# Layer 0 attention of a two-layer decoder: high and low halves stacked over 128 rows and columns, projections between the head steps

## Chip, cores and metric

One core of a Trainium2 chip (trn2) runs the whole program. The metric is device microseconds from launch to finish, the median of several runs, beside the same number for the kernel before.

## What is computed

The reference is a decoder trunk of two layers on 512 tokens of width 1024, in float32. Only layer 0's mixer is touched by the change:

```python
def _even_mixer(h, w_in, b_f, sinks, w_out, rel_bias):
    proj = h @ w_in                                   # 1024 -> 2312
    qa, ka, va, fa, qb, kb, vb = _split(proj, EVEN_SIZES)
    log_f = jax.nn.log_sigmoid(fa + b_f)
    F = jnp.cumsum(log_f, axis=1)
    out_a = _blocked_causal_attn(qa, ka, va, F)       # 8 heads of 64, bias F[t]-F[s]
    out_b = _swa_with_sinks(qb, kb, vb, sinks, rel_bias[:, :8])   # 8 heads, window 128, 2 kv heads
    return jnp.concatenate([out_a, out_b], axis=-1) @ w_out
```

Then come a squared-ReLU MLP, layer 1 (a sparse attention C and a latent attention D, with its own MLP) and a last norm; the change does not alter them.

## The kernel before, in words

All activations lie transposed, features on the 128 partitions and the 512 tokens along the columns. To keep float32 accuracy at the matmul's shorter type, each operand is split into a high half (the value rounded) and a low half (the rest), and one product is three matmuls into the same bank: high by high, low by high and high by low (`product`, L571 to L575). Weights come in "slabs" of 1024 x 128: SP loads one into `raw` (L480), ACT rounds it into `wh` (`split`, L954), POOL takes the rest into `wl` (L1287), and PE runs 24 matmuls over it. There are two `raw`, `wh` and `wl` slots, so a slab is split while the one before is multiplied. Layer 0 has 19 input slabs and 8 output slabs.

Every engine has its own instruction queue in the written order, and waits on counting semaphores; an instruction that waits holds all that stands behind it on its engine.

The order in layer 0 is: PE runs the input slabs one after another (forget gate `fa` first, then `ka`, `qa`, `va`, `kb`, `vb`, `qb`). After each slab DVE takes it out of its bank (`take_slab`, L1455), ACT writes the high half and DVE the low half (`projected`, L954 and L1414). The forget gate's logarithm and running sum are made between, on ACT (L1041, L1043) and DVE (L1526 to L1540), and POOL multiplies the result into one row set per head (L1312). Behind the last slabs come 16 head steps (8 heads A, then 8 heads B). In step s PE computes the scores of head s+2, the values of head s, and transposes the probabilities of head s+1. A head A has four score blocks, each a gate matmul of 128 rows (L691), three matmuls of 64 rows (L573 to L575, called from the score code) and the causal mask (L694). DVE finds the row maxima (L1588), ACT exponentiates (L1132), DVE divides (L1607), PE transposes (L742), ACT and DVE split the transposed probabilities (`probT_h`, `probT_l`), PE multiplies them with the values, three matmuls for each of four parts, and ACT and DVE split the output into `xh` and `xl`. The output projection then runs its 8 slabs; its first 7 row tiles are put ahead of the last head's values so that they cover the wait for it.

The head step on PE before, as it is written:

```python
if first <= s + 2 < last:
    scores(s + 2)
if first <= s:
    values(s)
if first <= s + 1 < last:
    turn_probs(s + 1)
```

## Time and profile before

| what | value |
|---|---|
| timed runs, median of 3 | 1320.89 us (1316.92, 1320.89, 1330.01) |
| profiled execution | span 1328.7 us from first to last instruction; the page gives no other time for it |
| PE busy | 1278.8 us, 96% of the span |
| DVE, ACT, POOL busy | 703.6, 489.5, 511.8 us |
| input slabs of layer 0 on PE | 16.3 to 139.9 us |
| its 16 head steps | 139.9 to 253 us |
| its output projection | 253 to 298.7 us |

The profile is one execution. Its durations are those of single instructions; a matmul's end is modelled and its successor starts before that, so the cost of a matmul in a stream is the distance from its start to the next start, not its listed duration. An engine's idle time counts only where PE, which sets the end nearly everywhere, waits for it.

### The profile page before, as it was taken

How to read it: one execution, taken by the hardware profiler on the slowest of the kernel's cores; microseconds unless marked ns; L12 is line 12 of the kernel's file. 1: busy time of each engine (PE TensorE's matmuls, PEld its weight loads, DVE VectorE, ACT ScalarE, POOL GpSimd, SP SyncE). 2: the span in 40 equal slices, each digit the busy share in tenths (PEclk: the TensorE clock that was granted, in tenths of full speed). 3: DMA queues.
4: the chain of work that ended last, by engine and by line, in shares of the span. 5: the costliest groups of instructions: out<-in, count | busy, mean ns of one | idle time of the engine just before them, and what ended most of it. 6: DMA issues, size and time to landing. Idle time of an engine off the chain costs nothing.

```text
span 1328.7 us, 16277 instructions
## 1 busy us (share of the span) xinstructions
PE 1278.8 (96%) x5905; PEld 1034.2 (78%) x5905; DVE 703.6 (53%) x1068; ACT 489.5 (37%) x884; POOL 511.8 (39%) x257
## 2 busy tenths in 40 slices
PE   6999899999999999999999899899999999999997
PEld 4788678787888888888777578677878888888886
DVE  5743576566426235155556889465664262351554
ACT  5423455433223223134334268453432232221332
POOL 1445321044444444445522355110444444444441
PEclk8999799999999999999879979799999999999998
DMA  5333000133333333333321100000333333333332
GB/s 147 82 95 92 19 17 17 41 98 93 95 95 96 97 97 104 97 95 95 79 64 48 48 17 25 17 25 1 97 93 95 95 96 97 100 103 95 95 95 79
DMA packets 188955, 100.84 MB, mean 76 GB/s; under 512 B 8710, under 2 KB 186161, under 8 KB 188898
## 3 DMA queue, kind: packets, MB, share of 16 engines
q1 hardware_dynamic: 188754, 100.02, 26.5%
q8 instruction: 35, 0.57, 0.2%
q14 instruction: 22, 0.18, 0.0%
q10 hardware_dynamic: 144, 0.07, 0.0%
HBM read 97.91 MB, written 2.16 MB: 75 GB/s over the span
## 4 chain that ended last, share of the span: by engine, by line
PE 83%; DVE 10%; ACT 3%; issue 2%; POOL 1%; DMA 1%; SPq 0%; ACTq 0%; DVEq 0%; POOLq 0%
PE bank L573 26%; PE bank L575 25%; PE bank L574 25%; PE bank L742 2%; DVE probs L1607 2%; DVE score L1666 2%; DVE best L1662 1%; DVE sqsum L1462 1%; ACT probs L1132 1%; PE bank L702 1%; DVE probT_l L1414 1%; PE bank L675 1%; PE bank L612 1%; PE bank L691 1%; DMA raw<-in_w_in_e 0%
## 5 line engine op out<-in xcount | busy, mean ns | idle before, releaser
L1287 POOL TENSOR_TENSOR wl<-raw,wh 128x1024 fp32r<-128x1024 f32 (+1 forms) x174 | 423.3, 2433 | 615.5 <-ACT wh L954 615.5
L573 PE MATMUL bank<-ur,wh 128*128 128x512 f32 x1024 | 399.3, 390 | 0.0
L574 PE MATMUL bank<-ur,wh 128*128 128x512 f32 x1024 | 398.4, 389 | 0.0
L575 PE MATMUL bank<-ur,wl 128*128 128x512 f32 x1024 | 398.4, 389 | 0.0
L954 ACT ACTIVATE wh<-raw 128x1024 fp32r<-128x1024 f32 (+1 forms) x174 | 183.7, 1056 | 581.0 <-PE bank L575 579.3
L574 PEld LDWEIGHTS bank<-ur,wh 128*128 128x128 f32 x1024 | 192.2, 188 | 40.5 <-issue 0.5
L573 PEld LDWEIGHTS bank<-ur,wh 128*128 128x128 f32 x1024 | 192.2, 188 | 40.4 <-issue 0.5
L575 PEld LDWEIGHTS bank<-ur,wl 128*128 128x128 f32 x1024 | 192.2, 188 | 39.7
L1561 DVE TENSOR_TENSOR xT<-bank,xT 128x512 f32<-128x512 f32 x64 | 44.2, 691 | 226.7 <-PE bank L575 226.7
L573 PE MATMUL bank<-xh,wh 128*128 128x512 f32 (+1 forms) x368 | 150.8, 410 | 7.9 <-DVE xl L1468 4.6
L1414 DVE TENSOR_TENSOR ur<-sq,ur 128x512 fp32r<-128x512 f32 x64 | 129.1, 2017 | 44.8 <-ACT ur L954 44.8
L574 PE MATMUL bank<-xl,wh 128*128 128x512 f32 (+1 forms) x368 | 147.0, 400 | 0.0
L575 PE MATMUL bank<-xh,wl 128*128 128x512 f32 (+1 forms) x368 | 146.9, 399 | 0.0
L573 PEld LDWEIGHTS bank<-xh,wh 128*128 128x128 f32 (+1 forms) x368 | 70.0, 190 | 29.9 <-issue 13.8
L1552 DVE TENSOR_TENSOR tbuf<-bank,rstd 128x512 f32<-128x512 f32 x64 | 44.2, 691 | 92.1 <-PE bank L575 91.7
L1132 ACT ACTIVATE probs<-bank,negmax 128x256 f32<-128x256 f32 (+5 forms) x128 | 63.8, 506 | 76.0 <-DVE negmax L1588 75.9
L575 PEld LDWEIGHTS bank<-xh,wl 128*128 128x128 f32 (+1 forms) x368 | 70.2, 191 | 16.8 <-issue 1.2
L574 PEld LDWEIGHTS bank<-xl,wh 128*128 128x128 f32 (+1 forms) x368 | 70.1, 190 | 15.9 <-issue 1.6
L1462 DVE TENSOR_TENSOR sqsum<-sqsum,sq 128x512 f32<-128x512 f32 x36 | 66.1, 1836 | 24.6 <-ACT sq L979 22.8
L1588 DVE TENSOR_REDUCE negmax<-bank 128x1 f32<-128x256 f32 (+5 forms) x128 | 55.2, 461 | 44.5 <-PE bank L575 28.1
L573 PE MATMUL bank<-ur 128*128 128x512 f32 (+10 forms) x116 | 52.5, 453 | 8.1 <-DVE tbuf L1656 5.2
L1414 DVE TENSOR_TENSOR probT_l<-bank,probT_h 128x512 fp32r<-128x512 f32 (+1 forms) x88 | 48.3, 598 | 16.0 <-ACT probT_h L954 15.6
(192 smaller groups left out, 1448.4 us busy)
## 6 DMA issues: line engine op xcount, KB each, us to landing
raw<-in_w_mlp SPq DMA_DIRECT2D x128, 512.0 KB, 3.9
raw<-in_w_in_e SPq DMA_DIRECT2D x18, 512.0 KB, 3.8
raw<-in_w_in_o SPq DMA_DIRECT2D x10, 512.0 KB, 3.8
raw<-in_w_out_e SPq DMA_DIRECT2D x8, 512.0 KB, 3.9
raw<-in_w_out_o SPq DMA_DIRECT2D x8, 512.0 KB, 3.8
strip_raw<-bias_rows SPq DMA_DIRECT2D x8, 256.0 KB, 3.1
out<-probs SPq DMA_DIRECT2D x4, 512.0 KB, 2.6
probs<-in_x SPq DMA_DIRECT2D x2, 512.0 KB, 4.5
```

The lines of the kernel that those rows point to most:

```text
L573: mm(dst, lhs[0], rhs[0], start=start, stop=False, skip_group_check=not check)
L574: mm(dst, lhs[0], rhs[1], start=False, stop=False, skip_group_check=not check)
L575: return mm(dst, lhs[1], rhs[0], start=False, stop=stop, skip_group_check=not check)
L742: done = nc.tensor.transpose(dst, probs[:, slot, c:c + P], ident[:, :])
L954: return nc.scalar.activation(dst, src, ACT.Copy, scale=scale)
L1132: e = nc.scalar.activation(probs[:, slot, pc:pc + w], bank[b][:, col:col + w], ACT.Exp, bias=negmax[:, slot, blk:blk + 1], accum_out=expsu ...
L1287: return nc.gpsimd.tensor_tensor(dst, a, b, ALU.subtract)
L1414: return v.tensor_tensor(dst, a, f(b), ALU.subtract)
L1462: v.tensor_tensor(sqsum[:, :], sqsum[:, :], sq[:, m % 2, :], ALU.add).then_inc(sq_added, 1)
L1552: v.tensor_tensor(t, ps, rstd[:, :], ALU.mult).then_inc(slab_taken, 1)
L1561: v.tensor_tensor(xT[:, m, :], ps, xT[:, m, :], ALU.add).then_inc(slab_taken, 1)
L1588: m = v.reduce_max(negmax[:, j % 2, blk:blk + 1], bank[b][:, col:col + w], AX.X, negate=True)
```

## The change

Layer 0 alone is rewritten.

- Scores of a head A: the query's high half (64 rows) and low half (64 rows) are stacked into one stationary operand of 128 rows, against the key's high half twice. A second matmul takes the high query again, beside rows that carry the gate's sums and constants, against the key's low half. So five matmuls per block become three, all of 128 rows. Heads B have two bias matmuls and two of 128 rows, where three of 64 rows were.
- Values: high and low half of one head's values stand beside each other in 128 columns, so each part has two matmuls instead of three. Rows 0 to 63 and 64 to 127 of the result are then added: ACT copies the first half out, DVE adds the second (`output_half`, `outputs_summed`), ACT rounds the sum (`output_hi`), POOL takes the rest for two heads together (`output_lo`).
- The stacked copies are made where a slab is taken: four ACT copies of 64 x 512 for a `ka` or `qa` slab, where one of 128 x 512 was, and two DVE subtractions of 64 x 512, where one of 128 x 512 was.
- Only 5 input slabs stand ahead of the heads. The others stand in the head steps by the table `SLABS_AT`, and the first two output slabs in steps 12 to 15. The gate is the third slab, with its 8 columns repeated 16 times.
- The transposes of a head A are cut: a last part of two stands a step later, behind the scores, in a bank that is used twice.

```diff
+SLABS_AT = {-2: (5,), -1: (6,), 0: (7,), 1: (8,), 2: (9, 10), 3: (11,), 4: (12, 13), 5: (14,), 6: (15,), 7: (16,), 9: (17,),
+            11: (18,)}
+V_LEFT_AT = {0: (6,), 7: (15,)}
+OUT_TILES_AT = {12: ((0, 0, 4),), 13: ((1, 0, 4),), 14: ((0, 4, 6), (1, 4, 6)), 15: ((0, 6, 7), (1, 6, 7))}
...
-                            mm(dst, fl[:, qs], gf[:, slot, 0:width], start=True, stop=False)
-                            product(dst, (qa[0][r:r + 64, t, qs], qa[1][r:r + 64, t, qs]),
-                                    (ka[0][r:r + 64, t, 0:width], ka[1][r:r + 64, t, 0:width]), start=False, stop=False)
+                            mm(dst, own["q"][:, e, qs], own["k1"][:, e, 0:width], start=True, stop=False)
+                            mm(dst, own["q2"][:, e, qs], own["k2"][:, e, 0:width], start=False, stop=False)
...
+            def bank_left(j, k):
+
+                uses = [(x, y) for x in range(2 * NH * (j // (2 * NH)), j + 1) for y in range(len(pt_banks(x)))
+                        if pt_banks(x)[y][0] == pt_banks(j)[k][0] and (x, y) < (j, k)]
+                if uses:
+                    x, y = uses[-1]
+                    pe.wait_ge(pt_lo, pt_before(x) + y + 1)
...
+                    vs, dst = tile[:, kt, P * e:P * (e + 1)], bank[6][:, q0:q0 + nq]
...
+                    mm(dst, vs, probT_h[:, pc:pc + nq], start=i == 0, stop=False, skip_group_check=not check)
+                    last = mm(dst, vs, probT_l[:, pc:pc + nq], start=False, stop=i == 3, skip_group_check=not check)
...
+            def first_step(s):
...
+                if s + 2 < 2 * NH:
+                    scores(s + 2)
+                if 0 <= s < NH:
+                    turn_probs(s, last_part)
...
+                for n in SLABS_AT.get(s, ()):
+                    first_slab(n)
...
+                if 0 <= s:
+                    first_values(s)
+                if 0 <= s + 1 < 2 * NH:
+                    turn_probs(s + 1, first_parts)
...
+            pe.wait_ge(att_lo, KT)
+            for i in range(2):
+                slab_tiles(N_OUT0 + i, [KT - 1], range(KT), att)
...
+                        for e in range(2):
+                            rows = slice(HD * e, HD * (e + 1))
+                            copy(own["q"][rows, e, :], t[rows, :])
+                            last = copy(own["q2"][HD:P, e, :], t[rows, :])
...
+            def first_step(s):
+
+                if NH <= s + 3 < 2 * NH:
+                    strip(s + 3)
+                if 0 <= s:
+                    probs_hi(s)
+                if 1 <= s:
+                    output_hi(s - 1)
+                if s + 2 < 2 * NH:
+                    exponentials(s + 2)
...
+                for n in SLABS_AT.get(s, ()):
+                    split_slab(n + 2)
+                for n in SLABS_AT.get(s, ()):
+                    if n not in V_LEFT:
+                        projected(n, EVEN[n][0], n)
+                if 0 <= s:
+                    output_half(s)
```

ACT's queue at the forget gate, before. `wh<-raw` is the rounding of a slab, L1041 and L1043 are the exponential and the logarithm:

```order
L954 ACTIVATE wh<-raw 128x1024 [waits slab_done,raw_loaded1]
L954 ACTIVATE wh<-raw 128x1024 [waits slab_done,raw_loaded0]
L1041 ACT_TABLE_LOAD [waits fg_in]
L1041 ACTIVATE sq<-sq 8x512 [waits slab_taken]
L1043 ACT_TABLE_LOAD
L1043 ACTIVATE sq<-sq 8x512 [waits fg_in]
L954 ACTIVATE wh<-raw 128x1024 [waits slab_done,raw_loaded1]
L954 ACTIVATE ur<-rstd_q 8x512 [waits fg_in]
```

The same place in the changed kernel, from the rounding of slab 3 to that of slab 5 (`ur<-tbuf` are the stacked copies; L1187 is the exponential, then the logarithm):

```order
L1081 ACTIVATE wh<-raw 128x1024 [waits slab_done,raw_loaded1]
L1081 ACTIVATE ur<-tbuf 64x512 [waits slab_taken]
L1081 ACTIVATE ur<-tbuf 64x512 x3
L1187 ACT_TABLE_LOAD
L1187 ACTIVATE sq<-sq 64x512 [waits fg_in]
L1081 ACTIVATE ur<-tbuf 64x512 [waits slab_taken]
L1081 ACTIVATE ur<-tbuf 64x512 x3
L1081 ACTIVATE wh<-raw 128x1024 [waits slab_done,raw_loaded0]
L1187 ACT_TABLE_LOAD
L1187 ACTIVATE sq<-sq 64x512 [waits fg_in]
L1081 ACTIVATE wh<-raw 128x1024 [waits slab_done,raw_loaded1]
```

The rounding of slab 4 stood directly behind that of slab 3; now it stands behind eight copies and the exponential.

PE's queue in a head step, before: the last score block of a head A (L691 the gate, L573 to L575 the 64-row products, L694 the mask), and behind it the values of the head that is two steps ahead:

```order
L691 MATMUL bank<-ur 128x512 [waits exp_done]
L573 MATMUL bank<-ur 128x512
L574 MATMUL bank<-ur 128x512
L575 MATMUL bank<-ur 128x512
L694 MATMUL bank<-causal,ident_b 128x128
L573 MATMUL bank<-probT_h,ur 128x512 [waits pt_lo]
L574 MATMUL bank<-probT_l,ur 128x512
L575 MATMUL bank<-probT_h,ur 128x512
```

The same place in the changed kernel: the last two score blocks, the two transposes that were cut off (L815), and the first matmul of a slab:

```order
L760 MATMUL bank<-ur 128x256 [waits exp_done]
L761 MATMUL bank<-ur 128x256
L762 MATMUL bank<-causal,ident_b 128x128
L760 MATMUL bank<-ur 128x512 [waits exp_done]
L761 MATMUL bank<-ur 128x512
L762 MATMUL bank<-causal,ident_b 128x128
L815 MATMUL bank<-fixed,probs 128x128 [waits pt_lo,probs_ready]
L815 MATMUL bank<-fixed,probs 128x128
L639 MATMUL bank<-xh,wh 128x512 [waits w_hi,w_lo,p_lo,slab_taken]
```

The gate matmul and one product are gone, and a slab now stands between scores and values, behind two transposes that wait for `pt_lo` of the same head's first bank.

DVE's queue from the taking of slab 8 (`qa2`) in step 1 to the low halves of the next head's probabilities, in the changed kernel (before, the subtractions of a slab stood among slabs alone):

```order
L1657 SCALAR_TENSOR_TENSOR tbuf<-bank,rstd 128x512 [waits p_lo,slab_done]
L1616 TENSOR_TENSOR ur<-tbuf,ur 64x512 [waits p_hi]
L1616 TENSOR_TENSOR ur<-tbuf,ur 64x512
L1840 TENSOR_TENSOR sq<-bank,sq 64x512 [waits o_half]
L1616 TENSOR_TENSOR probT_l<-bank,probT_h 128x512 [waits pt_hi] x2
```

The first `probT_l`, which gives `pt_lo`, stands behind the slab's subtractions, and these wait for ACT's copies (`p_hi`).

## Rows read from the trace of the kernel before

**Rows 1.** The page's first two parts: PE's busy time, and its granted clock in 40 slices.
```profile
PE 1278.8 (96%) x5905; PEld 1034.2 (78%) x5905; DVE 703.6 (53%) x1068; ACT 489.5 (37%) x884; POOL 511.8 (39%) x257
...
PEclk8999799999999999999879979799999999999998
```

**Rows 2.** Timeline of PE, one step of a head A: start, duration, engine, line.
```profile
172.34 1.31 PE L742 MATMUL bank<-fixed,probs 128*128 128x128 f32 x10 [0.61 <-DVE probs L1607]
173.41 0.31 PE L691 MATMUL bank<-ur 128*128 128x128 f32 x1
...
177.47 0.47 PE L573 MATMUL bank<-probT_h,ur 128*128 128x512 f32 x1
...
180.25 0.44 PE L742 MATMUL bank<-fixed,probs 128*128 128x128 f32 x2 [0.61 <-DVE probs L1607]
```

**Rows 3.** Timeline of PE, a head D of layer 1: 96 rows, no gate matmul.
```profile
818.39 0.22 PE L573 MATMUL bank<-ur 96*128 96x128 f32 x1
...
820.40 0.40 PE L575 MATMUL bank<-ur 96*128 96x512 f32 x1
...
820.68 0.48 PE L573 MATMUL bank<-probT_h,ur 128*128 128x512 f32 x1
```

**Rows 4.** Timeline of PE, one step of a head B.
```profile
216.66 0.25 PE L678 MATMUL bank<-strip_h,flip_r 128*128 128x2 f32 x1
...
220.65 0.39 PE L573 MATMUL bank<-probT_h,ur 128*128 128x256 f32 x1
...
222.44 0.99 PE L742 MATMUL bank<-fixed,probs 128*128 128x128 f32 x7 [0.16 <-DVE probs L1607]
```

**Rows 5.** PE's waits from 38 to 258 us: total, times, longest.
```profile
PE bank L742 <- DVE probs L1607: 6.4, 12, 3.2
PE bank L573 <- POOL wl L1287: 1.5, 1, 1.5
PE bank L573 <- DVE probT_l L1414: 1.2, 1, 1.2
```

**Rows 6.** Timeline of PE behind two waits, the first head and the second layer's norm.
```profile
143.20 2.37 PE L742 MATMUL bank<-fixed,probs 128*128 128x128 f32 x10 [3.17 <-DVE probs L1607]
...
155.87 1.93 PE L742 MATMUL bank<-fixed,probs 128*128 128x128 f32 x10
655.92 1.87 PE L612 MATMUL bank<-ones,sqsum 128*128 128x1 f32 x8 [2.50 <-DVE sqsum L1462]
...
658.22 0.63 PE L574 MATMUL bank<-xl,wh 128*128 128x512 f32 x1
...
662.47 0.39 PE L575 MATMUL bank<-xh,wl 128*128 128x512 f32 x1
```

**Rows 7.** Timeline of ACT: slab 4's rounding, gate (table load, sum rounded), four copies of `kb`.
```profile
38.70 1.06 ACT L954 ACTIVATE wh<-raw 128x1024 fp32r<-128x1024 f32 x1 [5.41 <-PE bank L575]
...
41.90 1.28 ACT L1043 ACT_TABLE_LOAD   x1
...
50.29 0.63 ACT L954 ACTIVATE ur<-rstd_q 8x512 fp32r<-8x512 f32 x1 [5.02 <-DVE rstd_q L1540]
...
110.72 2.54 ACT L954 ACTIVATE ur<-tbuf 64x512 fp32r<-64x512 f32 x4
```

**Rows 8.** Timeline of DVE: four 64 x 512 subtractions, probability lows, a subtraction beside POOL.
```profile
113.29 2.79 DVE L1414 TENSOR_TENSOR ur<-tbuf,ur 64x512 fp32r<-64x512 f32 x4 [2.90 <-ACT ur L954]
...
173.66 1.62 DVE L1414 TENSOR_TENSOR probT_l<-bank,probT_h 128x512 fp32r<-128x512 f32 x3 [0.60 <-ACT probT_h L954]
...
56.43 2.44 DVE L1414 TENSOR_TENSOR ur<-tbuf,ur 128x512 fp32r<-128x512 f32 x1 [0.33 <-ACT ur L954]
```

**Rows 9.** Timeline of POOL: a slab's rest, two of them, the gate's multiply.
```profile
110.90 2.40 POOL L1287 TENSOR_TENSOR wl<-raw,wh 128x1024 fp32r<-128x1024 f32 x1 [1.98 <-ACT wh L954]
55.95 5.18 POOL L1287 TENSOR_TENSOR wl<-raw,wh 128x1024 fp32r<-128x1024 f32 x2 [8.20 <-ACT wh L954]
107.35 1.57 POOL L1312 TENSOR_SCALAR ur<-ur,fixed 128x512 fp32r<-128x512 f32 x1
```

More of the change, by code:

```diff
@@ L75, in shape_constants @@
     ident = np.eye(P, dtype=np.float32)
-    hot = np.zeros((P, NH), np.float32)
-    for q in range(4):
-        hot[32 * q:32 * q + NH] = np.eye(NH)
+    gate = np.zeros((P, N_GATE), np.float32)
+    for r0 in (0, 32):
+        gate[r0:r0 + NH, 0] = -1
+        gate[r0 + NH:r0 + 2 * NH, 1] = 1
+        gate[r0 + NH:r0 + 2 * NH, 2:2 + NH] = np.eye(NH)
+        gate[r0:r0 + NH, 2 + NH:2 + 2 * NH] = np.eye(NH)
     pos = np.arange(S, dtype=np.float32)
@@ L402, in out_tile, with att, o_f32, head_slabs @@
             return {"A": 0, "B": 4, "C": 0, "D": 4}[attention(j)] + h // 2, 64 * (h % 2)
+        def att(a, k):
+            return att_a[a][:, k, :] if k < 4 else att_b[a][:, k - 4, :]
+        def o_f32(j):
+            return sq[:, (j // 2) % 2, :]
+        def head_slabs(j):
+            t = (j % NH) // 2
+            return (EVEN_AT[f"qa{t}"], EVEN_AT[f"va{t}"]) if attention(j) == "A" else (EVEN_AT[f"qb{t}"], EVEN_AT["vb"])
+        def repeated(t):
+            return t.rearrange("p (k g c) -> p k g c", k=KT, c=NH)
+        def gate_raw():
+            w = raw[:, FA % 2, 0:KT * NH].rearrange("p (k c) -> p k c", k=KT)
+            return w.unsqueeze(2).to_broadcast([P, KT, P // NH, NH])
+        def is_v(n):
+            return EVEN[n][0][0] == "v"
+        def v_rank(name):
+            return [e[0] for e in EVEN if e[0][0] == "v"].index(name)
+        def v_tile(name):
+            return vb if name == "vb" else pairs[int(name[2]) % 2]["v"]
+        def v_halves(t):
+            v4 = t[:, :, :].rearrange("p a (e c) -> p a e c", e=2)
+            return v4[:, :, :, 0:HD], v4[:, :, :, HD:P]
+        def c_before(j):
+            return sum(1 for i in range(j) if attention(i) == "C")
         def strip_count(j):
@@ L431, in normed @@
             return xn if norm[0:3] == "mlp" else (xh, xl)
-        def out_order(first):
-            return list(range(KT)) if first == 0 else [4, 5, 6, 7, 0, 1, 2, 3]
+        OUT_ORDER1 = [4, 5, 6, 7, 0, 1, 2, 3]
+        FIRST_STEPS = range(-2, 2 * NH)
         def head_steps(first, last):
-            return range(first - (4 if attention(first) == "D" else 3), last)
+            return range(first - 4, last)
         def latent(first, j):
@@ L545, in _ @@
             sp.dma_start(ukv_raw, w_ukv[0]).then_inc(low_loaded, 16)
-            for n in range(N_OUT0 + 4, N_MLP0):
+            for n in range(N_OUT0 + 3, N_MLP0):
                 load_slab(n)
@@ L1120, in heads @@
                         i = s - first
-                        act.wait_ge(slab_taken, N_OUT1 if first else N_OUT0)
+                        act.wait_ge(slab_taken, N_OUT1)
                         hi, _, src = late[first]
@@ L1368, in split_key, with output_lo @@
                 sub(kd[1][0:HD, slot, :], tbuf[0:HD, 1, :], kd[0][0:HD, slot, :].bitcast(F32)).then_inc(dq_lo, 1)
-            for n in range(N_OUT0 + 2):
-                if n in (N_OUT0 - 4, N_OUT0 - 3):
-                    prepare(n - (N_OUT0 - 4))
-                split(n % 2, n, NH if n == 0 else P)
-            heads(0, 2 * NH, head_steps(0, 2 * NH))
+            def output_lo(j):
+                tile, _ = out_tile(j)
+                pool.wait_ge(o_hi, j + 1)
+                sub(att(1, tile), o_f32(j), att(0, tile).bitcast(F32)).then_inc(att_lo, 1)
+            for n in range(LEAD + 2):
+                split(n % 2, n)
+            prepare(0)
+            for s in FIRST_STEPS:
+                if s + 3 < 2 * NH:
+                    prepare(s + 3)
+                for n in SLABS_AT.get(s, ()):
+                    split(n % 2, n + 2)
+                if 2 <= s and s % 2 == 0:
+                    output_lo(s - 1)
+            output_lo(2 * NH - 1)
             for n in range(N_OUT0 + 2, N_MLP0):
@@ L1613, in outputs_lo, with probs_lo, outputs_summed, first_step @@
                 sub(xl[r:r + HD, tile, :], out_bank(j)[r:r + HD, :], xh[r:r + HD, tile, :]).then_inc(o_lo, 1)
+            def probs_lo(s):
+                for k, (b, c0, w) in enumerate(pt_banks(s)):
+                    dve.wait_ge(pt_hi, pt_before(s) + k + 1)
+                    c = slice(512 * k, 512 * k + w)
+                    sub(probT_l[:, c], bank[b][:, c0:c0 + w], probT_h[:, c]).then_inc(pt_lo, 1)
+            def outputs_summed(s):
+                _, r = out_tile(s)
+                dve.wait_ge(o_half, s + 1)
+                o = o_f32(s)[r:r + HD, :]
+                v.tensor_tensor(o, bank[6][HD:P, :], o, ALU.add).then_inc(o_sum, 1)
+            def first_step(s):
+                if 0 <= s:
+                    probs_lo(s)
+                if s + 2 < 2 * NH:
+                    maxima(s + 2)
+                if 0 <= s + 1 < 2 * NH:
+                    normalise(s + 1)
+                for n in V_LEFT_AT.get(s, ()):
+                    projected(n, EVEN[n][0], n)
+                for n in SLABS_AT.get(s, ()):
+                    take_slab(n, HD ** -0.5 if EVEN[n][0][0] == "q" else 1.0)
+                for n in SLABS_AT.get(s, ()):
+                    if n not in V_LEFT:
+                        projected(n, EVEN[n][0], n)
+                if 0 <= s:
+                    outputs_summed(s)
             def heads(first, last, steps):
```

488 lines of the change are left out of this document (283 added, 205 removed).

## Prediction, made before the changed kernel ran

> **What bounds the kernel now.** I read the page first: PE is busy for 96% of the span, and no other engine for more than 53%, so what ends on PE sets the time, and a change is worth what it takes from PE's stream or puts between its instructions [rows 1]. The granted clock in the same rows has a dip around 140 to 157 us and others later. Then PE's timeline over the head steps. A step of a head A lasts from 172.34 to 180.25, 7.91 us: 1.07 of transposes, 4.06 of scores (173.41 to 177.47), and 2.78 of values, of which 0.61 is a wait for DVE's division [rows 2]. A head B's scores take 3.99 (216.66 to 220.65), its values 1.79 to the next step [rows 4]. PE's waits from 38 to 258 us add up to 6.4 + 1.5 + 1.2 = 9.1 us [rows 5]. Last, what a wait does to the clock: behind the wait of 3.17 us at 143.20 one step takes 12.67 us (to 155.87) instead of 7.3 [rows 6].
>
> **What the change takes away.** A head D shows what stacked scores will cost: its four blocks have three matmuls and the mask over nearly all rows, and no switch between operands of unlike height. They take 818.39 to 820.68, 2.29 us [rows 3]. One matmul fewer in each block is 0.23 for 512 columns (820.40 to 820.68, less 0.04 for the mask) and in proportion for 384, 256 and 128, together 0.64. So scores A cost 1.65 where 4.06 stood: 2.41 less. Only 0.64 x 2 of that is columns; the rest is the delay where the stationary operand goes from 128 rows to 64 and back. Values A lose four matmuls, 0.63. Per head A 3.04, times 8 = 24.3. Heads B: bias matmuls 0.47 for the first block, two more at 0.11, and 12 at 0.12 make 2.13 instead of 3.99; values lose four, 0.47. That is 2.33, times 8 = 18.6. PE's work falls by 42.9 us.
>
> The waits of 9.1 us and the half clock behind the first head (12.67 - 7.33 = 5.3, and 0.6 in the transposes after it) go too, since the heads no longer begin behind an idle PE: 6.0. Together **-58.0**.
>
> **What it adds.** None of this is hidden if PE waits somewhere else, so I laid the new queues out with the durations of the rows.
>
> Front: slab 0 has 1024 columns to be rounded instead of 64, and stands in front of everything; ACT 1.06 instead of 0.26, and a transfer of 512 KB instead of 32. No row shows it; between 0 and 3, I take **+1.0**.
>
> Gate: before, slab 4 was rounded at 38.70, long before PE wanted it [rows 7]. Now eight copies (2 x 2.54), a table load (1.28) and the exponential (0.63) stand ahead of it. From 40.7 this gives 47.7 for its high half and 50.2 for POOL's rest (2.40) [rows 9]. PE has ended slab 3 and the bias products at 46.8: a wait of 3.4. The logarithm follows at 49.6; DVE's part up to the sum takes 5.9 as before (ACT's 1.04 and its wait of 5.02 [rows 7]): 55.5. Then on ACT the rounding 0.6, the exponential's table 1.5, the bias rows 1.05 and slab 6's rounding 1.06, on POOL 2.40 and the gate rows of head 0, 1.57 [rows 9]: 63.8. PE has slab 4 and four transposes until 56.1, and the first scores cannot start before 63.8: 7.7 more. Sum 11.1, and 2.2 for the clock behind it (below): **+13.3**.
>
> Step -1: the transposes of head 0 wait for its division, which on DVE stands behind the subtractions of slab 5: 2.0, and 2.2 of clock: **+4.2**.
>
> Steps 1 to 5 of the heads A, the place that decides. Count from the last matmul of a slab in the step before. ACT sees the slab end at 0.45, rounds the next-but-one slab (0.96 to its next instruction), makes four copies (2.54) and is at 3.95. DVE's two subtractions start at 4.0 and take 1.4 (2.79 for four [rows 8]), the output's sum 0.7, the first probability lows 0.7: 6.8. Two transposes wait for that, and the next slab stands behind them. PE in the same time has values (1.54), eight transposes (0.86) and scores (1.65): it is there at 4.2. So it waits 2.7 in step 1; 2.9 in 2 and 4, where already the scores wait for the subtractions; 2.8 in 3, where a value slab comes in between; and 4.1 in 5, where `kb` has four subtractions: 15.4. What was cover before, slabs among themselves, is now inside the loop: slab, copies, subtractions, sum, lows, slab.
>
> The clock behind such waits: the wait of 2.50 us before 655.92 lies between two slabs that run without a gap, and behind it the matmuls last 0.63 instead of 0.39 until 662.4 [rows 6]. That is 6.5 us at 1.2 instead of 2.4 GHz, 3.2 lost, an estimate from these rows. The wait of 1.5 in [rows 5] had no such tail. I take 2.2 for each of the five waits, two thirds of it, since 0.8 of the 3.2 fell on the norm's small matmuls there: 11.0. Steps 1 to 5: **+26.4**.
>
> Heads B: two copies and two subtractions, but the subtractions fall into POOL's work on a slab. In the trace such a subtraction lasted 2.44 instead of 0.70 and ended 0.5 after POOL's instruction [rows 8, 9]. So the scores of steps 6, 8, 10 and 12 wait until 5.35 and PE is there at 2.6, 2.3, 2.1 and 2.1: 2.75 + 3.05 + 3.25 + 3.25 = 12.3. Steps 8 and 10 have no slab, and the division (maxima 1.3, 1.1) ends 1.2 after PE's values: 2.4. Clock for two of the four, 4.4. **+19.1**.
>
> End: the last row tile waits for the last head's output through four engines: ACT 0.6, DVE 0.7, ACT 0.6, POOL 1.3 and the signals: 3.6; before, a tile of the next slab covered it. Behind it both first output slabs end together, and slab 21 can only be split then (ACT 1.06, POOL 2.40, less PE's 0.7): 3.2. Clock 2.2: **+9.0**.
>
> Sum: -58.0 + 1.0 + 13.3 + 4.2 + 26.4 + 19.1 + 9.0 = **+15.0 us**. Against the profiled span of 1328.7 that is 1343.7; the span is 7.8 above the median of the timed runs, so I set it on the median: 1320.9 + 15 = **1336**.
>
> **Where a page of the Trainium skill says otherwise.** The rows have a DVE subtraction held up by a running POOL instruction, 2.44 instead of 0.70. The Trainium skill, "SBUF — State Buffer", section "SBUF: two separate sides", says that whichever of the two starts first holds the shared port pair for its whole instruction, a DVE instruction with two SBUF inputs included. By it the second subtraction of steps 1 to 5 would also stand behind POOL's gate rows (1.57 [rows 9]) whenever POOL is first, up to 1.4 in each step, and the sum would be +22; I have no row of that pair of instructions, and leave it to the second rival.
>
> **Rivals.**
> 1. The clock stays up: the waits are 2.7 to 4.1 us apart from dense work, and if PE's clock rides through them, all clock terms (2.2 + 2.2 + 11.0 + 4.4 + 2.2 = 22.0) fall away: -7, 1314. For it: the 1.5 us wait had no tail. Against: both longer waits of [rows 6] had one.
> 2. The loop is longer: POOL's gate rows hold the second subtraction (up to 7 in five steps), and each tail of the clock costs 3.2 as at 655.92 rather than 2.2 (another 5 to 8): about +28, 1349. For it: [rows 6, 8]; against: subtractions arrive just when POOL is done.
> 3. The loops do not close: ACT, DVE and POOL run ahead, the slabs cover them, and only gate, step -1 and end remain: -58 + 1.0 + 13.3 + 4.2 + 9.0 = -30.5, 1290. It would need DVE's lows to be early by 2.7 us in each step; that the engines are busy for half of the span is for it, their fixed order against it. With half of the waits left and no clock term it is 1301.
> 4. The gaps between operands stay: if the delay of scores is not the change of rows but the change of operand, the heads give only columns, about 20 instead of 43: 1358. Heads D speak against it [rows 3].
>
> **How the numbers follow.** My forecast (the loop with its clock) 0.43, rival 1 0.25, rival 2 0.15, rival 3 with its half 0.14, rival 4 0.03. A measurement of this kernel can tell about 1%, 13.2 us, from no change: the line lies at 1334, next to my number. Of the forecast's 0.43, with some 8 us either way, I count 0.27 as slower and 0.16 as same; rivals 2 and 4 are slower (0.18); rival 1 gives 0.22 same, 0.03 faster; rival 3 is faster. Slower 0.45, same 0.38, faster 0.17. The range reaches from rival 3's half, without its extreme, to a little past rival 2: 1306 to 1353.
>
> **What would show it.** Right: PE's timeline has scores A of 1.65 us without gaps; ACT's rounding of slab 4 behind eight copies, and PE idle near 47 and 56 us; in steps 1 to 5 transposes of two with a wait of 2.5 to 4 for DVE `probT_l`, and matmuls of 0.63 behind them; PE idle before the last row tile and again before the third output slab. Wrong: waits under 1 us at these two transposes (rival 3), or waits with matmuls of 0.39 behind them (rival 1), or scores that still take more than 2.5 us (rival 4).

## Result and the profile after

The changed kernel takes 1340.94 us (median; 1339.40 to 1347.41), the kernel before 1320.41: a ratio of 1.015, 95% interval 1.0096 to 1.0205, slower by 1.5%. The profiled execution of after has a span of 1340.5 us. Timed runs of one kernel lie up to 17 us apart (before from 1316.92 to 1334.06 over all its runs), so stretches of the traces are compared where they can be.

The page's first two parts, of after:
```profile
PE 1250.0 (93%) x5740; PEld 1017.2 (76%) x5745; DVE 705.0 (53%) x1079; ACT 513.7 (38%) x925; POOL 521.0 (39%) x261
...
PEclk8898888989999999999999979899999999999999
```
Against [rows 1] PE has 28.8 us less to do and ends later: it now waits, and the granted clock is below 0.9 in seven of the first nine slices, which cover layer 0's attention with its projections, instead of in two.

Where the time is gone shows in four stretches, each from PE's sum of one norm to that of a later one: layer 0's attention with its projections, its MLP, layer 1's attention, its MLP. Columns: window, its length, busy time and count of PE, PEld, DVE, ACT and POOL, granted clock, DMA share, GB/s. Before:
```profile
29.45:302.31 272.86, 262.00 (x1313) 209.31 (x1313) 161.48 (x286) 123.17 (x275) 87.11 (x54) 0.97 0.22 59
302.31:653.42 351.11, 350.25 (x1546) 289.48 (x1546) 157.30 (x154) 101.04 (x122) 166.79 (x72) 1.00 0.34 96
653.42:966.41 312.99, 293.60 (x1394) 229.66 (x1394) 213.94 (x450) 151.30 (x348) 100.16 (x64) 0.90 0.14 39
966.41:1314.11 347.70, 346.85 (x1532) 286.67 (x1531) 148.94 (x145) 94.44 (x110) 152.52 (x63) 1.00 0.32 92
```
And after:
```profile
30.73:319.25 288.52, 240.16 (x1154) 198.60 (x1153) 163.73 (x301) 146.93 (x316) 92.92 (x58) 0.88 0.20 56
319.25:673.69 354.44, 353.61 (x1547) 289.67 (x1546) 157.86 (x154) 100.92 (x122) 167.58 (x72) 1.00 0.34 95
673.69:975.32 301.63, 280.81 (x1390) 220.41 (x1394) 213.85 (x450) 151.16 (x348) 100.14 (x64) 0.94 0.15 41
975.32:1326.32 351.00, 350.19 (x1531) 286.86 (x1531) 149.53 (x145) 94.34 (x110) 153.10 (x63) 1.00 0.32 92
```
Up to the second norm after is 16.9 later (1.3 in front, 15.7 in the stretch). Then both MLPs, which the change leaves alone, take 3.3 more each, at a granted clock of 1.00 and without a wait: nothing in the forecast says so, and experiments 7 to 10 are about it. Layer 1's attention takes 11.4 less, since the profiled execution of before had more half clock there (0.90 against 0.94); its mean clock over the whole run, 0.965, is below the 0.974 to 0.980 of most of its timed runs.

PE's waits from 38 to 300 us, after (line, releaser, total, times, longest):
```profile
PE bank L815 <- DVE probT_l L1616: 14.5, 4, 5.3
PE bank L746 <- issue: 12.2, 4, 3.3
PE bank L639 <- POOL wl L1475: 5.9, 2, 3.4
PE bank L760 <- issue: 5.7, 2, 2.8
PE bank L760 <- POOL ur L1502: 3.9, 1, 3.9
PE bank L639 <- POOL ur L1475: 3.4, 1, 3.4
PE bank L815 <- DVE probs L1820: 1.3, 3, 1.0
```
The waits of [rows 5] are gone; these are new, 47 us in all (47.1 with one of 0.2 that is not shown). Line 815 with `probT_l` is the pair of cut-off transposes, lines 746 and 760 are the first matmuls of scores. "issue" names no releaser; the subtractions end there, as below.

Scores of a head A on PE, first and last block, and the transposes behind:
```profile
82.68 0.30 PE L760 MATMUL bank<-ur 128*128 128x128 f32 x1
...
84.13 0.40 PE L761 MATMUL bank<-ur 128*128 128x512 f32 x1
...
84.44 0.39 PE L815 MATMUL bank<-fixed,probs 128*128 128x128 f32 x2
```
1.76 us where [rows 2] had 4.06, without a gap: what the heads D showed [rows 3] holds, though 1.76 is a little more than the 1.65 of the forecast.

Step 1, the loop. ACT rounds a slab, then copies; DVE subtracts, adds the output's halves (not shown), makes the lows; POOL multiplies the gate rows beside it (the rows of 62.41 and of step 2, 109.97 and 110.04, are for comparison); PE's transposes wait for DVE's lows; then the clock:
```profile
90.82 1.06 ACT L1081 ACTIVATE wh<-raw 128x1024 fp32r<-128x1024 f32 x1 [1.72 <-PE bank L641]
91.78 2.54 ACT L1081 ACTIVATE ur<-tbuf 64x512 fp32r<-64x512 f32 x4
```
```profile
94.36 0.69 DVE L1616 TENSOR_TENSOR ur<-tbuf,ur 64x512 fp32r<-64x512 f32 x1 [2.91 <-ACT ur L1081]
...
95.06 1.08 DVE L1616 TENSOR_TENSOR ur<-tbuf,ur 64x512 fp32r<-64x512 f32 x1
...
96.89 1.29 DVE L1616 TENSOR_TENSOR probT_l<-bank,probT_h 128x512 fp32r<-128x512 f32 x2
...
109.97 1.39 DVE L1616 TENSOR_TENSOR ur<-tbuf,ur 64x512 fp32r<-64x512 f32 x2 [2.78 <-ACT ur L1081]
```
```profile
62.41 0.76 POOL L1502 TENSOR_SCALAR ur<-rstd_q,fixed 64x512 fp32r<-64x512 f32 x1
...
94.33 1.27 POOL L1502 TENSOR_SCALAR ur<-rstd_q,fixed 64x512 fp32r<-64x512 f32 x1
...
110.04 1.79 POOL L1502 TENSOR_SCALAR ur<-rstd_q,fixed 64x512 fp32r<-64x512 f32 x1
```
```profile
97.73 0.66 PE L815 MATMUL bank<-fixed,probs 128*128 128x128 f32 x2 [3.19 <-DVE probT_l L1616]
...
98.62 0.63 PE L640 MATMUL bank<-xl,wh 128*128 128x512 f32 x1
...
104.24 0.40 PE L639 MATMUL bank<-xh,wh 128*128 128x512 f32 x1
```
The slab ends at 90.5; 4 us later the first subtraction, 7 us later the transposes, and 0.63 matmuls nearly up to 104.24: the order of the forecast. The DVE and POOL rows show the two engines holding each other up. POOL's instruction takes 0.76 at 62.41, where DVE is idle for most of it. In step 2 DVE's pair is first (109.97) and takes its usual 1.39, and POOL's instruction takes 1.79, to 0.5 behind the pair's end. In step 1 the two begin within 0.03 of each other: the first subtraction takes its usual 0.69, POOL's instruction 1.27, and the second subtraction 1.08.

The gate and the end, on PE:
```profile
50.57 0.77 PE L639 MATMUL bank<-xh,wh 128*128 128x512 f32 x1 [3.42 <-POOL wl L1475]
...
63.23 0.47 PE L760 MATMUL bank<-ur 128*128 128x128 f32 x1 [3.94 <-POOL ur L1502]
...
275.36 0.79 PE L639 MATMUL bank<-ur,wh 128*128 128x512 f32 x1 [3.40 <-POOL ur L1475]
...
280.75 0.77 PE L639 MATMUL bank<-ur,wh 128*128 128x512 f32 x1 [2.47 <-POOL wl L1475]
```
What the half clock cost is an estimate, summed over windows of 2 us, each with (1 - granted clock) times PE's busy time; one of them, behind step 1's wait:
```profile
98.00:100.00 2.00, 2.00 (x7) 1.61 (x6) 1.33 (x5) 1.01 (x2) 0.00 (x0) 0.50 0.00 0
```
0.50 of 2.4 GHz is 1.2 GHz, and 1.00 us is lost here; step 1 loses 2.99. From 38 to 300 us such windows give 28.5 in after and 7.0 in before (the first head).

### The profile page after: what moved, and what is told of

The parts are those of the page before. It is cut to its first block, busy times and chain, and to the rows that moved or that the text cites. A ratio compares the mean times of both kernels' runs of the same rounds, so it can differ in the third digit from the quotient of the medians.

```text
span 1340.5 us, 16051 instructions
## 1 busy us (share of the span) xinstructions
PE 1250.0 (93%) x5740; PEld 1017.2 (76%) x5745; DVE 705.0 (53%) x1079; ACT 513.7 (38%) x925; POOL 521.0 (39%) x261
## 4 chain that ended last, share of the span: by engine, by line
PE 79%; DVE 10%; ACT 4%; issue 4%; POOL 1%; DMA 1%; SPq 0%; ACTq 0%; DVEq 0%; POOLq 0%
PE bank L639 24%; PE bank L641 24%; PE bank L640 24%; PE bank L815 2%; DVE score L1908 2%; ACT ur L1081 1%; DVE best L1904 1%; DVE probs L1820 1%; DVE sqsum L1664 1%; ACT probs L1265 1%; DVE probT_l L1616 1%; DVE ur L1616 1%; PE bank L770 1%; ACT wh L1081 1%; DMA raw<-in_w_in_e 1%
## 5 line engine op out<-in xcount | busy, mean ns | idle before, releaser
L1475 POOL TENSOR_TENSOR wl<-raw,wh 128x1024 fp32r<-128x1024 f32 x174 | 426.2, 2450 | 663.6 <-ACT wh L1081 663.6
L639 PE MATMUL bank<-ur,wh 128*128 128x512 f32 x1088 | 425.3, 391 | 5.9 <-POOL ur L1475 3.4
L640 PE MATMUL bank<-ur,wh 128*128 128x512 f32 x1088 | 427.6, 393 | 0.0
L1081 ACT ACTIVATE wh<-raw 128x1024 fp32r<-128x1024 f32 x174 | 184.5, 1060 | 576.5 <-PE bank L641 573.7
L639 PE MATMUL bank<-xh,wh 128*128 128x512 f32 x304 | 130.5, 429 | 11.1 <-DVE xl L1670 6.2
L640 PE MATMUL bank<-xl,wh 128*128 128x512 f32 x304 | 125.1, 412 | 0.0
L641 PE MATMUL bank<-xh,wl 128*128 128x512 f32 x304 | 124.6, 410 | 0.0
L639 PEld LDWEIGHTS bank<-xh,wh 128*128 128x128 f32 x304 | 62.1, 204 | 28.8 <-issue 16.4
L640 PEld LDWEIGHTS bank<-xl,wh 128*128 128x128 f32 x304 | 61.8, 203 | 13.1 <-issue 0.7
L641 PEld LDWEIGHTS bank<-xh,wl 128*128 128x128 f32 x304 | 61.1, 201 | 14.1
L1081 ACT ACTIVATE ur<-sq 128x512 fp32r<-128x512 f32 (+1 forms) x80 | 50.5, 631 | 39.2 <-DVE sq L1769 38.1
```

The source lines that it names most:

```text
L639: mm(dst, lhs[0], rhs[0], start=start, stop=False, skip_group_check=not check)
L640: mm(dst, lhs[0], rhs[1], start=False, stop=False, skip_group_check=not check)
L641: return mm(dst, lhs[1], rhs[0], start=False, stop=stop, skip_group_check=not check)
L1081: return nc.scalar.activation(dst, src, ACT.Copy, scale=scale)
L1475: return nc.gpsimd.tensor_tensor(dst, a, b, ALU.subtract)
```

## Experiments

My theory was the order theory: the loss is waits that the other engines' fixed order puts on PE, with the clock behind them. Rivals: each wait is only for the result that it names; the engines need that time in any order; and, after the first traces, the place of a tile in SBUF. "Stretch 1" is from the first norm's sum to the second's (288.5 in after), free of what happens later.

### 1. Slabs 4 and 6 rounded earlier in the gate

```
             split_slab(3)
+            split_slab(4)
             projected(0, EVEN[0][0], 0)
...
-            split_slab(4)
             gate_function(1)
             split_slab(5)
+            split_slab(6)
             gate_rounded()
...
-            split_slab(6)
             projected(3, EVEN[3][0], 3)
```


> The changed kernel (1340.9 us) with slabs 4 and 6 rounded earlier in ACT's order around the gate. Order theory: the 3.42 us wait at 47.15 is ACT's order and goes; slab 4 starts at 47.0; the logarithm comes 1.06 earlier and slab 6 no longer stands between the sum's rounding and POOL's gate rows, so the first scores start near 59.7 instead of 63.2, behind one wait of about 7 us instead of 3.42 + 3.94; with one half-clock tail instead of two (2.9) the time falls by 3.5 + 2.9 to about 1334.5 (1331 to 1338). Rival, the gate's own chain sets the first scores: they still start at 62 to 63, the wait of 3.42 only joins the other one, and the time is 1337 to 1341.

1339.8 us, stretch 1 282.4. The wait of 3.42 is gone, but the first scores start at 62.30 behind one wait of 8.88, only 0.9 earlier: the rival, though not for its reason. DVE, then POOL:
```profile
41.32 2.62 DVE L1734 TENSOR_SCALAR probs<-probs,bfor 64x512 f32<-64x512 f32 x1
...
54.74 3.24 DVE L1753 TENSOR_TENSOR_SCAN rstd_q<-sq,probs 64x512 f32<-64x512 f32 x1
```
```profile
41.26 2.40 POOL L1475 TENSOR_TENSOR wl<-raw,wh 128x1024 fp32r<-128x1024 f32 x1 [4.08 <-ACT wh L1081]
...
54.21 2.70 POOL L1475 TENSOR_TENSOR wl<-raw,wh 128x1024 fp32r<-128x1024 f32 x1 [0.76 <-ACT wh L1081]
```
The same two DVE instructions took 0.48 and 1.22 in after. POOL's rests, moved ahead, now run across them, and the two lose 4.2 us by it; the running sum ends at 57.98 instead of 55.75, where my theory had it 1.1 earlier. Stretch 1 is 6.1 shorter mainly because less of it ran at half clock (19.5 instead of 28.5): there is one stretch of it at the gate instead of two, and behind step 1's wait, the same as in after, there is none in this execution:
```profile
95.83 0.41 PE L815 MATMUL bank<-fixed,probs 128*128 128x128 f32 x2 [3.20 <-DVE probT_l L1616]
```

### 2. The two cut-off transposes behind the slab

```
-                if 0 <= s < NH:
-                    turn_probs(s, last_part)
...
                 for n in SLABS_AT.get(s, ()):
                     first_slab(n)
+                    if 0 <= s < NH and n == SLABS_AT[s][0]:
+                        turn_probs(s, last_part)
```
ACT and DVE split the third part of the transposed probabilities at the same place.

> The changed kernel (1340.9 us) with the two cut-off transposes of steps 0 to 7 behind the step's first slab, and their high and low parts at that place in ACT's and DVE's order. Order theory: the waits of 3.19, 3.42, 5.34 and 2.55 us before these transposes (14.5) and the half clock behind the first three (2.99 + 1.34 + 2.03 = 6.4) go, because the slab now lies where the copies and subtractions run; the values wait for the third low part, some 0.7 us in each of 8 steps (5.6); the waits of 2.8 before scores 4 and 6 stay. 1340.9 - 14.5 - 6.4 + 5.6 = 1325.6 (1320 to 1331). Rival, the engines need this time in every step whatever their order: the waits come back before the first transposes of the next step or before scores 4 and 6, which rise to over 5 us, and the time is 1336 to 1342.

1344.06 us, stretch 1 286.1: the order theory's 1325.6 is missed by 18. The waits before the transposes are gone, but six of 1.7 to 2.8 (13.6 in all) before the last values have come, and those before scores 4 and 6 are 3.2 and 3.4. My edit had overlooked a buffer: the exponentials two heads on write into the probabilities that these transposes read, so they too moved behind the slab and stood on ACT ahead of the third part. It tells neither theory from the other.

### 3. Key and query slabs two steps ahead

```
-SLABS_AT = {..., 5: (14,), 6: (15,), 7: (16,), 9: (17,), 11: (18,)}
+SLABS_AT = {..., 5: (14,), 6: (15, 16), 7: (17,), 9: (18,)}
...
+        ... a[1][:2] + a[2][:2] + a[1][2:] + a[3][:2] + a[2][2:] ...
```


> The changed kernel (1340.9 us) with another order of the slabs: every key and query slab is projected two steps ahead of its scores instead of one. Direct theory: the six waits before scores 4, 6, 8, 10, 12, 14 (2.85 + 2.84 + 2.78 + 2.89 + 3.26 + 3.25 = 17.9) are for the slab that has just ended, and go, with their half clock (some 12): about 1311. Order theory: behind each slab the subtractions still stand in front of the probability lows in DVE's order, so the wait only moves to the next instruction that needs these, the two transposes in steps 2 and 4 (2.8 each) and the values in step 8; three or four of six come back: 1330 to 1341.

1339.88 us, stretch 1 282.9. All six waits before scores are gone, and nearly all of their time stands elsewhere. PE's waits from 76 to 262 us:
```profile
PE bank L816 <- DVE probT_l L1617: 22.7, 6, 7.2
PE bank L851 <- DVE probT_l L1617: 5.0, 2, 2.7
PE bank L816 <- DVE probs L1821: 3.8, 4, 1.7
```
31.5 us against 33.5 in after. The waits moved to the next instruction that needs DVE's lows, as the order theory has it; the direct theory (1311) falls.

### 4. The order undone: copies and subtractions behind the next step's probabilities

On top of experiment 3, on ACT (on DVE the same, behind the division; the slabs `vb` and `qb1` also change places):
```
                     exponentials(s + 2)
-                for n in V_LEFT_AT.get(s, ()):
+                if NH <= s + 3 < 2 * NH:
+                    strip(s + 3)
+                for n in sorted(V_LEFT_AT.get(s, ()) + tuple(n for n in SLABS_AT.get(s - 1, ()) if n not in V_LEFT)):
                     projected(n, EVEN[n][0], n)
                 for n in SLABS_AT.get(s, ()):
                     split_slab(n + 2)
-                for n in SLABS_AT.get(s, ()):
-                    if n not in V_LEFT:
-                        projected(n, EVEN[n][0], n)
```


> The changed kernel (1340.9 us) with key and query slabs two steps ahead of their scores and, in ACT's and DVE's order, a slab's copies and subtractions behind the next step's probability parts, maxima and division instead of ahead of them; the strip's rounding behind the exponentials. Order theory: slab, copies, subtractions, lows, slab is no longer a loop, and of the 33.3 us that PE waits from 80 to 255 us (0.95 + 17.64 + 12.18 + 2.55) at most 8 stay, with half clock of some 12 instead of 28.5: about 1300 (1294 to 1310). Rival, ACT and DVE need that time in each step whatever the order: 20 us or more of the waits stay before other instructions, and the time is 1320 to 1340.

1310.13 us, against before 0.9938 (0.9896 to 0.9979); stretch 1 257.0, 31.6 less than after. ACT, then PE, step 1:
```profile
86.30 2.56 ACT L1082 ACTIVATE ur<-tbuf 64x512 fp32r<-64x512 f32 x4
88.88 1.06 ACT L1082 ACTIVATE wh<-raw 128x1024 fp32r<-128x1024 f32 x1
```
```profile
92.59 0.41 PE L816 MATMUL bank<-fixed,probs 128*128 128x128 f32 x2 [0.64 <-DVE probT_l L1614]
```
The copies lie beside the slab, and the transposes wait 0.64 instead of 3.19. The order theory stands: of the 33.3 us that PE waited in the head steps 13.5 stay, where the rival wanted 20 or more. Waits of 2.6 and 5.3 stay behind the two steps with two slabs, where eight and six copies now stand together, and shorter ones of 5.7 in all elsewhere. I had allowed 8: the other 5.5, and 16.0 of lost clock instead of 12, make up nearly all of the 10 us above my figure.

### 5 and 6. PE kept busy in three of the waits

```
+                for _ in range({1: 14, 3: 15, 5: 23}.get(s, 0)):
+                    ...
+                    mm(pj(n)[:, :], xh[:, 0, 0:P], xh[:, 0, :], start=True, stop=True)
                 if 0 <= s < NH:
                     turn_probs(s, last_part)
```


> The changed kernel (1340.9 us) with 14, 15 and 23 matmuls of 512 columns on PE, whose results are overwritten unread, in the waits of steps 1, 3 and 5 (3.19, 3.42, 5.34 us; at 0.227 each). They take no time that was not waited anyway and leave PE busy up to the transposes. Clock theory: the three stretches of 0.63 matmuls behind these waits go, 2.99 + 1.34 + 2.03 = 6.4: about 1334.5 (1332 to 1338), and matmuls of 0.39 follow the two transposes. Rival, the half clock there has another cause than PE's idleness: matmuls of 0.63 remain and the time is 1340 to 1343.

Stretch 1 279.6, 8.9 less; matmuls of 0.39 follow the transposes, and the clock costs 16.4 instead of 28.5. The profiled execution took 1337.0, within the forecast, but the other four 1344.2 to 1345.7, no less than after. I repeated it with `ur` at another place (experiment 9 below, 1332.35), where the times scatter least:

```
+        USIZE = 19456
+        ur = sb("ur", [P, USIZE], F32R)
         ident_b = sb("ident_b", [P, P], BF16)
...
+                for _ in range({1: 14, 3: 15, 5: 23}.get(s, 0)):
...
```


> The changed kernel with ur at 141440 (1332.35 us, its 12 runs within 1331.28 to 1334.98), and the 14, 15 and 23 unread matmuls in the waits of steps 1, 3 and 5. Clock theory: the half clock that the trace of ur at 141440 shows behind these three waits and behind the scores of step 2 (2.92 + 1.45 + 1.99 + 2.95 of PE's time, 9.3) goes and nothing comes in its place: 1323 (1320 to 1327), with a mean granted clock over 0.964. Rival: what is saved there comes back as half clock behind later waits or in the MLPs and the second layer, as the timed runs of the first fill suggest: 1330 to 1335 with a clock of 0.957 to 0.96.

1334.72 us. Stretches 1 and 3, with the fill:
```profile
30.38:310.82 280.44, 243.20 (x1206) 201.40 (x1205) 163.63 (x301) 146.54 (x316) 92.89 (x58) 0.92 0.21 58
...
661.92:970.36 308.44, 288.01 (x1390) 226.32 (x1394) 213.87 (x450) 151.08 (x348) 100.09 (x64) 0.92 0.15 40
```
and without it (with the MLPs, for experiment 9):
```profile
31.33:320.35 289.02, 240.78 (x1154) 199.56 (x1153) 163.64 (x301) 146.80 (x316) 92.89 (x58) 0.88 0.20 56
320.35:671.46 351.11, 350.26 (x1547) 289.48 (x1546) 157.29 (x154) 101.04 (x122) 166.77 (x72) 1.00 0.34 96
671.46:970.03 298.57, 278.04 (x1394) 218.02 (x1394) 213.73 (x450) 150.97 (x348) 100.19 (x64) 0.96 0.15 41
970.03:1317.74 347.71, 346.86 (x1532) 286.67 (x1531) 149.16 (x145) 94.44 (x110) 152.45 (x63) 1.00 0.32 92
```
8.6 less in layer 0, the clock theory's 9.3 nearly whole; 9.9 more in layer 1, in the same instructions, where the granted clock is 0.92 instead of 0.96. Most timed runs with the fill lie at 1333.6 to 1336.4, two at 1326.6 and 1327.2. Of the nine waits of steps 1, 3 and 5 in the traces of after, experiment 1 and experiment 9, eight were followed by half clock; of the six that were filled in the two traces here, none. So idle PE is what lowers the clock behind these waits, and what that saves need not last to the end. Why layer 1 lost it is open.

### 7 to 10. Where the tile `ur` lies

The change makes the constants' tile 10 columns wider; `ur`, which holds the hidden activations, lies behind it and moves from byte 151168 of each partition to 151232. The weights lie at 73856.
```
-        fixed = sb("fixed", [P, P + N_GATE])
+        fixed = sb("fixed", [P, P + N_GATE + 16])
```


> The changed kernel (1340.9 us) with 16 more unused columns in the constants' tile, so that the large tile ur, which holds the hidden activations, starts at a multiple of 128 bytes again (before 151168, after 151232, here 151296). From the sum of the second norm to that of the third, all in code that the change leaves as it was, the trace of before takes 351.1 us and that of after 354.4, with 226.7 and 228.9 ns from one 512-column matmul to the next at a granted clock of 1.0 in both. Address theory: the moving operand's start costs it; here 226.7 ns and 351.1 us again, in the second MLP as well, with the output projections about 7 us: 1334 (1329 to 1338). Rival, another property of the changed program, such as where its instructions lie: 354.4 us, 1338 to 1343.

1361.1 us, and 361.1 in the first MLP (below): the theory of a multiple of 128 falls, and the place matters more than I thought. The kernel before, with `ur` moved to 151232, and with it only the small tiles behind the constants:
```
-        fixed = sb("fixed", [P, P + NH])
+        fixed = sb("fixed", [P, P + NH + 10])
```


> The kernel before (1320.4 us) with 10 more unused columns in the constants' tile, so that ur starts at 151232 as in the changed kernel; nothing else. Address theory: 228.9 ns from matmul to matmul in both MLPs, 354.4 us between the sums of the second and third norm, and about 7 us more: 1327 (1323 to 1331). Rival, another property of the changed program: 226.7 ns, 351.1 us, 1318 to 1323.

1336.36 us (1324.01 to 1338.82), against before 1.0082 (1.0046 to 1.0119); the median is above my range, the profiled execution (1324.27) in it. Stretch 2 with `ur` at 151296, then in the kernel before with `ur` at 151232:
```profile
321.54:682.61 361.07, 360.31 (x1547) 289.54 (x1546) 157.84 (x154) 100.89 (x122) 167.08 (x72) 1.00 0.33 93
```
```profile
301.33:655.77 354.44, 353.63 (x1546) 289.67 (x1546) 157.92 (x154) 100.95 (x122) 167.27 (x72) 1.00 0.34 95
```
So the 3.3 us come with `ur`'s place, not with the change's instructions. The next theory was that the distance to the weights counts. `ur` declared ahead of the small tiles, at 141440, a multiple of 512 from the weights, as before:
```
+        USIZE = 19456
+        ur = sb("ur", [P, USIZE], F32R)
         ident_b = sb("ident_b", [P, P], BF16)
...
         mask_c = sb("mask_c", [P, 1152], BF16)
-        USIZE = 19456
-        ur = sb("ur", [P, USIZE], F32R)
```


> The changed kernel (1340.9 us) with ur declared ahead of the small tiles, at 141440, distance 0 modulo 512 to the weights; nothing else. Relative-address theory: 226.7 ns from matmul to matmul, 351.1 and 347.7 us in the stretches of the MLPs, some 7 us less: 1334 (1328 to 1339). Rival: 228.9 ns or more, 1340 or more.

1332.35 us (1331.28 to 1334.98), 8.6 less than after, with 351.11 and 347.71 in the MLPs (rows of experiment 6). Then the weights themselves moved by 64 bytes, and `ur` with them:
```
+        gap = sb("gap", [P, 16])
         wh = sb("wh", [P, 2, 1024], F32R)
```


> The changed kernel with 64 unused bytes ahead of wh: the weights start at 73920, ur at 151296. Relative-address theory: the distance modulo 512 between ur and the weights stays 64, as in the changed kernel, so the MLPs keep 228.9 ns and 354.4 us, although ur lies where it took 232.4 to 233.3 ns; the projections, whose moving operand xh stays at 32896, now have a distance of 64 too and go from 226.7 to some 229. Absolute-address theory: 232 to 233 ns and 360 us in the MLPs, projections unchanged at 226.7.

1350.44 us. The MLP keeps 354.5 although `ur` lies at 151296, where it took 361.1; and 20 matmuls of a projection, whose operand `xh` has not moved, take 4.67 us, 233.5 ns each:
```profile
323.81:678.31 354.50, 353.68 (x1546) 289.67 (x1546) 157.87 (x154) 101.04 (x122) 167.15 (x72) 1.00 0.34 95
```
```profile
86.71 0.39 PE L640 MATMUL bank<-xh,wh 128*128 128x512 f32 x1
...
91.38 0.39 PE L642 MATMUL bank<-xh,wl 128*128 128x512 f32 x1
```
The distance decides. Its direction counts too: 64 bytes the other way cost 233.5 ns, not the 229 that I expected.

### 11 and 12. All together

Experiment 4, the constants' tile widened as in experiment 7, and, on PE, the gate and the end (ACT's and POOL's order to match, and six row tiles of the first two output slabs kept for behind the last values):
```
+                if s == -2:
+                    first_slab(LEAD)
                 if s + 2 < 2 * NH:
                     scores(s + 2)
...
             pe.wait_ge(att_lo, KT)
-            for i in range(2):
-                slab_tiles(N_OUT0 + i, [KT - 1], range(KT), att)
+            slab_tiles(N_OUT0, [KT - 1], range(KT), att)
+            slab_tiles(N_OUT0 + 1, range(5, KT), range(KT), att)
```


> As the run before it, and: ur at a multiple of 128 bytes; in the gate slab 4 rounded first, slab 5 ahead of the first scores on PE, and slab 6's rest behind the first head's gate rows on POOL; at the end six tiles of the first two output slabs kept for behind the last values, and the first output slab ended before the second. Order theory with the address theory: 7 for the address, some 5 of the gate's 7.4 with a tail of 2.9, some 4 of the end's 5.9 with 2 of clock, on top of 1300: about 1279 (1268 to 1293), faster than before by over 2%. Rival, the waits only move: 1310 to 1335.

1325.81 us (the profiled execution 1312.83): stretch 1 fell to 249.4, but the MLPs took 359.7 and 357.7, since `ur` lay at 151296, where the theory of experiment 7 wanted it. PE also waited 4.3 before the second head's scores, and 2.6 and 5.3 behind the steps with two slabs. With `ur` at 141440, and the first of two slabs copied beside the second:
```
                 for n in SLABS_AT.get(s, ()):
                     split_slab(n + 2)
+                    if n != SLABS_AT[s][-1]:
+                        projected(n, EVEN[n][0], n)
```

> All edits of the run before it, but ur declared ahead of the small tiles, so that it starts at 141440, and in a step with two slabs the first one's copies and subtractions lie beside the second slab instead of behind both (the waits of 2.55 and 5.26 us at 124.79 and 156.81). Relative-address theory: the time of a matmul goes with the distance between the starts of its two operands in SBUF modulo 512 bytes; for ur against the weights wh (73856) it is 0 before, 64 after, 128 in the two runs with a padded tile at 151296, and here 0; the MLPs take 351.1 and 347.7 us again instead of 359.7 and 357.7, which is 18.6 less, the waits 7.8 with two tails of 1.7 less: about 1311 - 19 - 11 = 1281 span (1275 to 1297 timed). Rival, only the address before (151168) is fast: 354 or more in each MLP, 1290 to 1310.

1283.29 us (1281.83 to 1285.55), against before 0.9683 (0.9636 to 0.9729): 3.2% faster than before, and better than both kernels. The first MLP takes 351.1 again. Stretch 1:
```profile
30.18:266.97 236.79, 219.82 (x1153) 182.53 (x1153) 161.95 (x301) 146.83 (x316) 86.89 (x58) 0.97 0.24 68
```
Stretch 1 is 51.7 below after and 36.1 below before: with another order of the queues the stacked halves give most of what PE saves. The order alone, without the stacked halves, was not run; the kernel before had only 9.5 of waits and 7.0 of lost clock there to gain by it.

## Why the prediction was right, and where it was not

The time (1336 against 1340.9), the range and the likeliest case (slower, by 1.5% where I had set 1% as what can be told; the interval's lower end is 0.96%) were right. By its own terms, up to the second norm, in us:

| term | forecast | measured | from |
|---|---|---|---|
| PE's work | -42.9 | -43.4 | 15.7 of stretch 1, less 37.6 of waits (47.1 - 9.5) and 21.5 of clock (28.5 - 7.0) |
| old waits; old half clock | -9.1; -6.0 | -9.5; -7.0 | all gone |
| front | +1.0 | +1.3 | first norm at 30.73, was 29.45 |
| gate | +13.3 | +13.2 | 3.42 + 3.94, clock 5.8 |
| step -1 | +4.2 | +1.0 | wait of 0.95, no half clock |
| steps 1 to 5 | +26.4 | +28.6 | 3.19 + 2.85 + 3.42 + 2.84 + 5.34, clock 11.0 |
| heads B | +19.1 | +23.1 | 2.79 + 2.89 + 3.25 + 3.25, one of 2.55, clock 8.3 |
| end | +9.0 | +9.3 | 3.40 + 2.47, clock 3.4 |
| sum | +15.0 | +16.9 | with 0.3 of rounding and small waits |
| both MLPs | 0 | +6.6 | 354.44 - 351.11, 351.00 - 347.70 |

The first line is what is left when the waits and the clock are taken off, so the sum must come out. PE's busy time bears it out: without the half clock it falls from 262.00 - 7.0 to 240.16 - 28.5, by 43.3.

Points where it missed:
- **The sum as a whole left out a term.** It said what the change adds, and the wider constants' tile was not in it. Its 6.6 us are a third of the 20.5 measured. Without it (experiment 9) the change is at 1332.35 against 1318.95, 1.0065 (1.0033 to 1.0097): +13.4 in the medians beside a forecast of +15.0, and +16.9 in the traces. A reader of the first median alone would have taken the forecast for too low by 5; its own terms lie between the two, with errors of both signs in the table.
- **Gate.** The sum is right, the parts are not: the second wait is 3.94, not 7.7, above all because slab 4 ran at half clock behind the first wait, which took 2.7 that PE would otherwise have waited; the clock behind the second wait cost 3.1, not 2.2. The 47.7 for slab 4's high half was right by luck: the working starts the copies at 40.7, where they began at 39.97, and leaves out the rounding itself (1.06); it ended at 47.88.
- **Heads B, "clock for two of the four":** all four waits had half clock behind them. The division's wait (2.4) came elsewhere: the cut-off transposes of step 7 waited 2.55, since POOL's rests of a slab and of an output stood ahead of the strip that ACT rounds before the probabilities. No half clock followed that one.
- **Step -1:** the division of head 0 was 1.0 late, not 2.0.
- **Sums.** The 3.2 before the third output slab is 2.8 by its own terms (1.06 + 2.40 - 0.7); measured 2.47. Half of the waits and no clock term make 1299, not 1301, and the range from 1306 leaves that case out, although the text begins the range there.

The rivals: the clock did not stay up (rival 1). The loops closed in after; with the order undone, in experiments 4 and 12, they did not, and the last time lies below rival 3's 1290. Rival 4 falls with scores of 1.76. Rival 2's mechanism is real and small: steps 1 to 5 waited 2.2 more than forecast, and DVE's subtractions in them took 0.4, 0.6 and 1.1 more than alone in steps 1, 3 and 5. The gate rows that the rival names held the second subtraction in step 1 alone; in steps 2 to 4 POOL's instruction was the one held (1.74 to 1.80 instead of 0.76), and in steps 3 and 5 other instructions of POOL, the output's rest first, ran beside the subtractions.

I had set against the forecast what the Trainium skill, "SBUF — State Buffer", section "SBUF: two separate sides", says: of a DVE and a GpSimd instruction that want the shared port pair, the one that starts first keeps it for its whole length. The trace agrees where the starts lie apart: POOL's instruction at 110.04, 0.07 behind DVE's pair, took 1.79 instead of 0.76, and in experiment 1 DVE's 0.48 became 2.62, to 0.3 behind POOL's end; by that rule I should have expected it. In step 1 POOL's record begins 0.03 before DVE's, and yet the first subtraction was not held: so close, the records do not tell who was first.

## What to carry to other kernels

When a change makes the bounding engine faster, write down for each other engine what it does between two of that engine's instructions, in its own order; a loop through three queues costs more than it looks, moving one wait only shows the next, and putting work that is needed late behind work that is needed soon gives it all back. Compare stretches that the change should leave alone before explaining the total: here they held a third of it. After any change of a tile's width, look at where the tiles behind it now start.

## What the runs showed that I had not expected

- The time from one 512-column matmul to the next, at a granted clock of 1.00, goes with the distance in SBUF between the starts of its moving operand and its weights. At 77312, 67584 and -40960 bytes it is 226.7 ns (MLP before, MLP in experiment 9, projections); at 77376, with `ur` at 151232 or 151296, 228.9; at 77440, 232 to 233; at -41024, 233.5. The distances with 226.7 are multiples of 512, but 256 fits all of these too: the period is open, and so is which accesses meet.
- Of two waits of 3.2 us at the same place, one was followed by 6 us of half clock (after, 97.73) and one by none (experiment 1). And layer 1's attention took from 298.6 to 313.0 us in the stretches shown here, with the same instructions and a mean clock of 0.96 to 0.90; what sets it is open.
